# Decoder layer with mixture of experts: experts 62 and 63 joined by one-hot products in PSUM

## The chip, the cores and the metric

One core of a Trainium2 chip runs one decoder layer. The metric is device time in microseconds for one execution. The profiled execution is one such run with the hardware profiler on; its span reaches from the first to the last instruction.

## The reference

320 tokens (256 of a prompt, 64 of eight short samples) of 1024 values pass a mixer block (RG-LRU heads beside spatial-gating heads, one input and one output projection) and then a mixture of 64 experts with 8 chosen per token, plus one shared expert. What matters here is the end:

```python
hid = silu(einsum('nd,edf->nef', x, exp_w_gate)) * einsum('nd,edf->nef', x, exp_w_up)
routed = einsum('nef,efd->nd', hid * gates[..., None], exp_w_down)
x = x + g_f * (routed + shared)          # g_f: a gate row per sequence
y = rmsnorm(x, final_norm_g)
```

`gates` is zero for the experts that a token did not choose. Everything is float32.

## The kernel before

The mixer block and the routing take roughly the first quarter of the span. Then the 64 experts pass one after the other. The weights of an expert are 1 MB each for gate, up and down; SP issues their loads into four rotating slots (`gu`, `dn`), each as soon as `gu_done` or `y_ready` says that its slot is free (`load_gu`, L361 and L362; `load_dn`, L368). Only the rows of the tokens that chose the expert are computed, at most 128 of them, in two blocks of 64; the second block, and a second gather and scatter, are left out where the expert has no more than 64 tokens (`is_full`).

For each expert e, in this order of dependence:

- POOL gathers the token rows from HBM by index, three experts ahead (`gather`, L547), and TensorE turns them (`turn_x`, L1087 and L1091); VectorE and ScalarE move them out of banks 2 and 3 (L1627, L744).
- TensorE multiplies by gate and up (`gate_up`, L1115), into bank 0 or 1.
- ScalarE makes silu and a copy (`gates`, L751, L752), VectorE their product (`hidden`, L1634), TensorE turns it in bank 4 (`turn_h`, L1132), VectorE copies it (`ht`, L1641).
- TensorE multiplies by down (`down`, L1151) into banks 5 and 6; VectorE and ScalarE scale each row by its token's gate while they move it to `yo` (`y0`, L1648; `y1`, L761).
- POOL adds the rows to an accumulator in HBM by an indirect DMA with addition (`scatter`, L565, L571, or an empty DMA, L575, for a missing second half). Even experts go to accumulator 0, odd ones to accumulator 1. The scatter of expert e waits for that of e - 2, and so do the copies into the `yo` buffer that both use.

Each engine runs its own list, written by hand in `body`: TensorE does gate/up of e, then turns hid of e - 1, turns x of e + 1 and multiplies down of e - 1. After the last pass it turns hid of 63 and does its down. The shared expert's part has been multiplied by g_f and added to `x` long before, in passes 10 to 15 (`shared_sum`, L1563, L1564).

An expert that had more than 128 tokens would need further rounds. These stand in the program inside an `If` on each engine (`more_rounds`), and are jumped over here.

The end: POOL waits until all scatters have landed (`scatters_landed`) and raises `routed` (L613). SP then issues six loads (L438) that bring both accumulators into `xn` and `sh`, token tile by token tile (tiles of 128, 128 and 64 tokens). VectorE adds them, multiplies by `gmod` (the rows of g_f) and adds `x` (L1738, L1740, L1742), ScalarE squares and sums (L820), VectorE and ScalarE make the reciprocal root (L1714, L1716, L822), VectorE scales by it and by the final gain (`out`, L1718), and SP writes the tile (L444). VectorE does `out` of a tile behind the three sums of the next tile. The final gain is loaded by SP right behind the last weights (L416).

## Time and profile before

| | us |
|---|---|
| median of 3 runs | 778.68 (777.18 to 780.59) |
| the profiled execution | 780.85 |
| its span | 778.8 |
| TensorE busy in the span | 689.0 (88%) |
| VectorE, ScalarE, POOL busy | 329.9, 222.6, 304.9 |
| mean granted clock of TensorE | 0.969 |

Busy time counts an engine's compute instructions; a TensorE that is busy need not be at its peak. The page divides the span into 40 equal slices and gives for each the busy share in tenths:

```profile
PE   4999999998999999999999999997899878988910
DVE  4161668378544424443333433333334334233326
ACT  4034602132233311232223323232223223223202
POOL 0050112114155644356436544464446554363220
PEclk9999999999999999999999999999999999999975
DMA  8997999864799999999999999999999999999752
```

A slice is 19.5 us. The last three hold the last weights, the last products and the end described above.

### The profile page before, as it was taken

Reading aid. Unit: us, or ns where it says so; the run is one execution under the profiler, and the core shown is the slowest. Engines: PE = TensorE matmul, PEld = TensorE weight load, DVE = VectorE, ACT = ScalarE, POOL = GpSimd, SP = SyncE. Lnnn points to the kernel's source line nnn. Section 1 sums busy time; section 2 is a strip of 40 time slices with the busy share of each in tenths; the row PEclk is TensorE's granted clock in tenths of the full one; section 3 lists DMA queues with packets and bytes.
Section 4 is the critical chain, followed back from the end, with each engine's and each line's share of the span. In section 5 each row is a group of like instructions: output and inputs, shape, how many; then the busy total and the mean of one; then the engine's idle time right before and its main releaser. Section 6 shows DMA issues by size and latency. Waiting matters only on the chain.

```text
span 778.8 us, 14944 instructions
## 1 busy us (share of the span) xinstructions
PE 689.0 (88%) x5081; PEld 386.2 (50%) x5082; DVE 329.9 (42%) x613; ACT 222.6 (29%) x380; POOL 304.9 (39%) x322
## 2 busy tenths in 40 slices
PE   4999999998999999999999999997899878988910
PEld 3666556454555554455555565553455434544500
DVE  4161668378544424443333433333334334233326
ACT  4034602132233311232223323232223223223202
POOL 0050112114155644356436544464446554363220
PEclk9999999999999999999999999999999999999975
DMA  8997999864799999999999999999999999999752
GB/s 354 424 334 284 370 408 362 357 248 164 257 345 375 397 411 393 390 392 389 398 380 387 395 396 398 391 404 404 412 414 395 394 405 412 402 400 402 280 145 86
DMA packets 59517, 279.49 MB, mean 359 GB/s; under 512 B 19027, under 2 KB 19391, under 8 KB 32072
## 3 DMA queue, kind: packets, MB, share of 16 engines
q1 hardware_dynamic: 36112, 252.72, 79.9%
q0 software_dynamic: 23136, 25.28, 13.5%
q10 hardware_dynamic: 216, 0.79, 0.3%
q8 instruction: 32, 0.52, 0.3%
q14 instruction: 21, 0.17, 0.1%
HBM read 272.83 MB, written 26.30 MB: 384 GB/s over the span
## 4 chain that ended last, share of the span: by engine, by line
PE 70%; DMA 19%; DVE 5%; issue 2%; SPq 1%; ACT 1%; POOL 0%; POOLq 0%; DVEq 0%; ACTq 0%
PE bank L1115 31%; PE bank L1151 15%; DMA gu<-in_exp_w_up 14%; PE bank L856 4%; PE bank L874 4%; PE bank L977 4%; PE bank L1091 3%; DMA gu<-in_lru_in_w 3%; PE bank L844 2%; PE bank L1132 2%; PE bank L1208 1%; DMA sh<-acc_rows 1%; PE bank L1087 1%; PE bank L877 1%; PE bank L1060 1%
## 5 line engine op out<-in xcount | busy, mean ns | idle before, releaser
L1115 PE MATMUL bank<-gu,et 128*64 128x256 f32 x2480 | 289.3, 387 | 23.6 <-DMA gu<-in_exp_w_up 19.2
L1115 PEld LDWEIGHTS bank<-gu,et 128*64 128x64 f32 x2480 | 183.3, 139 | 145.0 <-issue 69.5
L565 POOL DMA_INDIRECT acc_rows<-et,idx x64 | 104.1, 1627 | 239.2 <-DVE et L1648 141.1
L1151 PE MATMUL bank<-dn,et 128*64 128x512 f32 x632 | 149.7, 602 | 12.3 <-issue 10.1
L1641 DVE COPY et<-bank 128x256 f32<-128x256 f32 x64 | 27.2, 424 | 254.2 <-PE bank L1132 254.2
L751 ACT ACTIVATE et<-bank 64x512 f32<-64x512 f32 x64 | 37.9, 592 | 262.5 <-PE bank L1115 262.5
L1151 PEld LDWEIGHTS bank<-dn,et 128*64 128x64 f32 x632 | 40.4, 136 | 79.2 <-issue 79.2
L761 ACT ACTIVATE et<-bank,mb 128x512 f32<-128x512 f32 x64 | 44.0, 687 | 118.1 <-PE bank L1151 101.7
L1648 DVE TENSOR_SCALAR et<-bank,mb 128x512 f32<-128x512 f32 x64 | 48.1, 751 | 67.3 <-PE bank L1151 57.7
L1634 DVE TENSOR_TENSOR et<-et 64x512 f32<-64x512 f32 x64 | 67.8, 1060 | 0.4 <-ACT et L752 0.4
L575 POOL DMA_DIRECT2D small<-halfc x49 | 55.7, 1138 | 0.0
L1627 DVE COPY et<-bank 128x512 f32<-128x512 f32 x64 | 44.2, 691 | 12.8 <-PE bank L1091 11.9
L547 POOL DMA_INDIRECT et<-xn_rows,idx x32 | 35.9, 1122 | 33.3 <-DVE idx L1623 27.0
L874 PE MATMUL bank<-gu,xT 128*128 128x512 f32 x96 | 44.8, 616 | 0.0
L744 ACT ACTIVATE et<-bank 128x512 f32<-128x512 f32 x64 | 38.2, 597 | 4.4 <-PE bank L1091 2.1
L547 POOL DMA_INDIRECT xn<-xn_rows,idx x32 | 35.0, 1094 | 10.6 <-issue 9.7
L752 ACT ACTIVATE et<-bank 64x512 f32<-64x512 f32 x64 | 38.1, 595 | 1.6
L856 PE MATMUL bank<-xT,gu 128*128 128x320 f32 x128 | 35.5, 435 | 2.3 <-DVE xT L1308 1.2
L856 PEld LDWEIGHTS bank<-xT,gu 128*128 128x128 f32 x128 | 24.0, 190 | 12.9 <-DMA gu<-in_lru_in_w 1.8
L977 PE MATMUL bank<-gu,xT 128*128 128x512 f32 x64 | 28.2, 595 | 0.2 <-ACT xT L706 0.2
L555 POOL DMA_DIRECT2D small<-halfc x49 | 28.4, 579 | 0.0
L874 PEld LDWEIGHTS bank<-gu,xT 128*128 128x128 f32 x96 | 18.2, 196 | 20.4 <-issue 20.1
(290 smaller groups left out, 600.0 us busy)
## 6 DMA issues: line engine op xcount, KB each, us to landing
dn<-in_exp_w_down SPq DMA_DIRECT2D x64, 1024.0 KB, 23.6
gu<-in_exp_w_up SPq DMA_DIRECT2D x63, 1024.0 KB, 24.6
gu<-in_exp_w_gate SPq DMA_DIRECT2D x62, 1024.0 KB, 21.4
gu<-in_ada_rest SPq DMA_DIRECT2D x5, 2048.0 KB, 10.1
gu<-in_mix_w SPq DMA_DIRECT2D x3, 2048.0 KB, 13.9
mb<-in_ada_rest SPq DMA_DIRECT2D x3, 2048.0 KB, 11.6
gu<-in_lru_in_w SPq DMA_DIRECT2D x4, 1024.0 KB, 17.3
gu<-in_sgu_in_w SPq DMA_DIRECT2D x2, 2048.0 KB, 19.6
```

The lines of the kernel that those rows point to most:

```text
L547: pool.indirect_dma_start(xg[u % XB][:, 0, :], None, xn_half, bass.IndirectOffsetOnAxis(ap=idx[:, u, 0:1], axis=0), bounds_check=2 * T - 1 ...
L565: pool.indirect_dma_start(acc_rows[u % 2], bass.IndirectOffsetOnAxis(ap=idx[:, u, 0:1], axis=0), yo[:, u % 2, 0, :], None, bounds_check=2 ...
L575: pool.dma_start(skipped[:, U + u:U + u + 1], halfc[0:1, :]).then_inc(scattered[u % 2], 16)
L761: act.activation(yo[:, u % 2, 1, :], bank[6][:, :], ACT.Copy, scale=tt[:, bass.ds(i * U + u, 1), 1, 1]).then_inc(s["y1_evac"], 1)
L856: mm = pe.matmul(prj_bank(c)[:, 0:T], lru_w[k // 4][:, k % 4, col:col + P], xT[:, k, :], start=(k == 0), stop=(k == KT - 1))
L874: mm = pe.matmul(b[:, 0:width], xT[:, k, t0:t0 + n], w[:, k, :], start=(k == 0), stop=(k == KT - 1))
L977: mm = pe.matmul(b[:, :], xT[:, k, t0:t0 + n], w[c][:, k, :], start=(k == 0), stop=(k == KT - 1))
L1115: mm = pe.matmul(bank[u % 2][64 * c:64 * c + 64, b * FE:(b + 1) * FE], xt[:, b, k % 4, k // 4, :], w[c][:, k * FE:(k + 1) * FE], start=(k ...
L1151: mm = pe.matmul(bank[5 + b][64 * c:64 * c + 64, :], hT[:, b, j, :], dn[:, dslot(u), j * D + c * HALF:j * D + (c + 1) * HALF], start=(j == ...
L1627: dve.tensor_copy(xt[:, 0].rearrange("p k h n -> p (k h n)"), bank[2][:, :]).then_inc(s["xt0_evac"], 1)
L1634: dve.tensor_tensor(hid[0:64].rearrange("t b j p -> t b p j"), sg[0:64, :].rearrange("t (b p j) -> t b p j", b=2, j=2), up[0:64, :].rearra ...
L1648: dve.tensor_scalar(yo[:, u % 2, 0, :], bank[5][:, :], tt[:, bass.ds(i * U + u, 1), 0, 1], None, ALU.mult).then_inc(s["y0_evac"], 1)
```

## The change

- The scatters of experts 62 and 63 are gone. Their rows go to `yo` unscaled. VectorE builds for each of the two experts a matrix `tail_hot` that holds, for each of its up to 128 rows and each of the 320 tokens, the row's gate where the row is that token and zero elsewhere (`last_hots`, during the pass of expert 58, from token numbers that POOL writes once).
- TensorE sums in PSUM, for each token tile and each half of the columns: accumulator 0 and accumulator 1, each multiplied by the identity (`rows`), and `tail_hot` times `yo` for both experts (`expert`). That is eight products per tile.
- SP reads accumulator 0 as soon as the scatters up to expert 60 have landed, and accumulator 1 when the first read and the scatter of expert 61 have landed (`acc_read`). The load of the final gain moves behind both reads.
- TensorE turns hid of 62 ahead of gate/up of 63. The first two identity products (accumulator 0, tile 0) stand ahead of down of 63, which writes banks 7 and 0. The others stand behind it (`last_sums`).
- VectorE multiplies the sums in PSUM by `gmod` and adds `x`, for all three tiles (`fold`), and then does the three `out`s. `fold` stands in the `Else` of the second round's `If`. `gmod` gets the second half of the sample's rows once more on partitions 64 to 127 (an extra DMA on ScalarE's queue).
- ScalarE loads the table of the root ahead of the squares. Its silu no longer raises a semaphore of its own.
- Further rounds, if any, start from accumulators set to zero again.

```diff
...
+iota_tok = mbf[:, 1600:1600 + T]
+tail_hot = mbf[:, 1600 + T:1600 + 3 * T].rearrange("p (e t) -> p e t", e=2)
+TAIL = NE - 2
+Y_BANK = ((5, 6), (7, 0))
+SUM_BANK = ((2, 3), (1, 4), (5, 5))
 bank = [ctx.enter_context(nc.psum_tensor(f"bank{b}", [P, 512], F32)) for b in range(8)]
...
             load_gu(0, i, u)
             load_dn(0, *back(i, u))
     load_dn(0, NE // U - 1, U - 1)
+    def acc_read(b, dst):
+        for t, (t0, n) in enumerate(TILES):
+            sync.dma_start(dst[0:n, t, :], acc_rows[b][2 * t0:2 * (t0 + n), :].rearrange("(p h) n -> p (h n)", h=2)).then_inc(acc_back[t], 16)
+    sync.wait_ge(s["pre_done"], 6)
+    sync.wait_ge(scattered[0], 16 * TAIL)
+    acc_read(0, sh)
+    sync.wait_ge(s["xt_ready"], NE)
+    for t in range(3):
+        sync.wait_ge(acc_back[t], 16)
+    sync.wait_ge(scattered[1], 16 * TAIL)
+    acc_read(1, xn)
     sync.wait_ge(s["gu_done"], SLOTS + 1)
     sync.dma_start(gn[:, :], io["final_norm_g"].rearrange("(o n) -> o n", o=1).to_broadcast([P, D])).then_inc(s["gn_fin"], 16)
     sync.wait_ge(s["flags"], 1)
...
-
-    sync.wait_ge(s["routed"], 1)
-    sync.wait_ge(s["pre_done"], 6)
-    for t, (t0, n) in enumerate(TILES):
-        for b, dst in ((0, xn), (1, sh)):
-            sync.dma_start(dst[0:n, t, :], acc_rows[b][2 * t0:2 * (t0 + n), :].rearrange("(p h) n -> p (h n)", h=2)).then_inc(acc_back[t], 16)
     for turn, t in enumerate(FIN_ORDER):
         t0, n = TILES[t]
...
         for u in range(U):
             if not (last and u >= U - AHEAD):
                 gather(r, i + (u + AHEAD) // U, (u + AHEAD) % U)
-            if not (first and u == 0):
+            if not (first and u == 0 or r == 0 and last and u == U - 1):
                 scatter(r, i if u else i - 1, (u - 1) % U)
     def rounds(r):
...
         body(r, 0, first=True)
         with pool.Fori(1, NE // U - 1) as i:
             body(r, i)
+        if r == 0:
+            pool.wait_ge(s["tb_mm"], TOP)
+            pool.iota(iota_tok, allow_small_or_imprecise_dtypes=True, pattern=[[2, T]], base=-OOB, channel_multiplier=0).then_inc(s["iota_in"], 1)
         body(r, NE // U - 1, last=True)
-        scatter(r, NE // U - 1, U - 1)
+        if r:
+            scatter(r, NE // U - 1, U - 1)
     def scatters_landed(r):
         for b in range(2):
...
     def y1(r, i, u):
...
             act.wait_ge(scattered[u % 2], 16 * (e - u % 2))
         else:
             act.wait_ge(s["sh_hid"], 3)
+        if r == 0 and isinstance(e, int) and e >= TAIL:
+            b = bank[Y_BANK[e - TAIL][1]]
+            act.activation(yo[64:P, u % 2, 0, :], b[0:64, :], ACT.Copy).then_inc(s["y_part"], 1)
+            act.activation(yo[64:P, u % 2, 1, :], b[64:P, :], ACT.Copy).then_inc(s["y1_evac"], 1)
+            return
         act.activation(yo[:, u % 2, 1, :], bank[6][:, :], ACT.Copy, scale=tt[:, bass.ds(i * U + u, 1), 1, 1]).then_inc(s["y1_evac"], 1)
     def body(r, i, first=False, last=False):
...
                 act.wait_ge(s["gf_wrote"], 64)
                 act.dma_start(gmod[:, 0, :], mod_rows[0:1, 5 * D:6 * D].to_broadcast([P, D])).then_inc(s["gf_in"], 16)
                 act.dma_start(gmod[0:64, 1, :], mod_rows[1:NSEQ, 5 * D:6 * D].rearrange("q (o n) -> q o n", o=1).to_broadcast([NB, NT, D])).then_inc(s["gf_in"], 16)
+                act.dma_start(gmod[64:P, 1, HALF:D], mod_rows[1:NSEQ, 5 * D + HALF:6 * D].rearrange("q (o n) -> q o n", o=1).to_broadcast([NB, NT, HALF])).then_inc(s["gf_in"], 16)
             if first and r == 0 and u == 1:
                 spread_table(0)
             if not (last and u == U - 1):
...
     more_rounds(1)
+    act.activation(small[0:1, 59:60], ones[0:1, 0:1], ACT.Sqrt)
     for t in FIN_ORDER:
         n = TILES[t][1]
-        act.wait_ge(s["fin_sq"], 3 * t + 3)
-        act.activation(sqy[0:n, :], xn[0:n, t, :], ACT.Square, accum_out=fss[0:n, t:t + 1]).then_inc(s["fin_rs"], 1)
+        act.wait_ge(s["fin_sq"], t + 1)
+        act.activation(sqy[0:n, :], x[0:n, t, :], ACT.Square, accum_out=fss[0:n, t:t + 1]).then_inc(s["fin_rs"], 1)
         act.wait_ge(s["rs_in"], 2 + 2 * FIN_ORDER.index(t) + 2)
         act.activation(frs[0:n, t:t + 1], frs[0:n, t:t + 1], ACT.Sqrt).then_inc(s["fin_rs"], 1)
...
         e = r * NE + i * V + u
         pe.wait_ge(ld_dn[dslot(u)], 4 * (e - u % SLOTS) + 16)
         pe.wait_ge(s["ht_evac"], e + 1)
+        out = Y_BANK[0]
         if isinstance(e, int) and e == 0:
             pe.wait_ge(s["sh_hid"], 3)
+        elif r == 0 and isinstance(e, int) and e == NE - 1:
+            out = Y_BANK[1]
         else:
             pe.wait_ge(s["y0_evac"], e)
             pe.wait_ge(s["y1_evac"], e)
...
         def blocks(b):
             for j in range(2):
                 for c in range(2):
-                    mm = pe.matmul(bank[5 + b][64 * c:64 * c + 64, :], hT[:, b, j, :],
+                    mm = pe.matmul(bank[out[b]][64 * c:64 * c + 64, :], hT[:, b, j, :],
                                    dn[:, dslot(u), j * D + c * HALF:j * D + (c + 1) * HALF], start=(j == 0), stop=(j == 1))
             return mm
+        if r == 0 and isinstance(e, int) and e == NE - 1:
+            pe.wait_ge(s["pre_done"], 6)
+            pe.wait_ge(s["up_evac"], NE - 1)
         with pe.If(full):
             blocks(1)
         blocks(0).then_inc(s["y_ready"], 1)
...
         now = is_full(r, i, 0)
         before = None if first else is_full(r, i - 1, V - 1)
         for u in range(V):
+            end = r == 0 and last and u == V - 1
+            if end:
+                turn_h(r, i, u - 1, before)
             gate_up(r, i, u, now)
...
-            if before is not None:
+            if before is not None and not end:
                 turn_h(r, i if u else i - 1, (u - 1) % V, before)
...
             body(r, i)
         before = body(r, NE // V - 1, last=True)
         turn_h(r, NE // V - 1, V - 1, before)
+        if r == 0:
+            pe.wait_ge(s["xt0_evac"], NE)
+            pe.wait_ge(s["xt1_evac"], NE)
+            rows(0, 0)
         down(r, NE // V - 1, V - 1, before)
+    def sums(t):
+        n = TILES[t][1]
+        return [bank[SUM_BANK[t][c]][64 * c * (t // 2):64 * c * (t // 2) + n, :] for c in range(2)]
+    def rows(t, b):
+        n = TILES[t][1]
+        pe.wait_ge(acc_back[t], 16 * b + 16)
+        for c in range(2):
+            pe.matmul(sums(t)[c], ident[0:n, 0:n], (sh, xn)[b][0:n, t, c * HALF:(c + 1) * HALF], start=(b == 0), stop=False)
+    def expert(t, v):
+        t0, n = TILES[t]
+        pe.wait_ge(s["y_part"], 2 * v + 2)
+        pe.wait_ge(s["y0_evac"], TAIL + v + 1)
+        pe.wait_ge(s["y1_evac"], TAIL + v + 1)
+        for c in range(2):
+            mm = pe.matmul(sums(t)[c], tail_hot[:, v, t0:t0 + n], yo[:, v, c, :], start=False, stop=(v == 1))
+        if v:
+            mm.then_inc(s["fin_mm"], 1)
+    def last_sums():
+        pe.wait_ge(s["ohd_done"], FIRST + 4)
+        expert(0, 0)
+        pe.wait_ge(s["up_evac"], NE)
+        pe.wait_ge(s["ht_evac"], NE)
+        rows(1, 0)
+        rows(0, 1)
+        expert(0, 1)
+        rows(1, 1)
+        expert(1, 0)
+        expert(1, 1)
+        rows(2, 0)
+        rows(2, 1)
+        expert(2, 0)
+        expert(2, 1)
     rounds(0)
+    last_sums()
     most = pe.value_load(cnt_i[0:1, NE:NE + 1], min_val=0, max_val=T + SHIFTS - 1)
...
         dve.wait_ge(s["y_ready"], e + 1)
         if not (isinstance(e, int) and e < 2):
             dve.wait_ge(scattered[u % 2], 16 * (e - u % 2))
+        if r == 0 and isinstance(e, int) and e >= TAIL:
+            b = bank[Y_BANK[e - TAIL][0]]
+            dve.tensor_copy(yo[0:64, u % 2, 0, :], b[0:64, :]).then_inc(s["y_part"], 1)
+            dve.tensor_copy(yo[0:64, u % 2, 1, :], b[64:P, :]).then_inc(s["y0_evac"], 1)
+            return
         dve.tensor_scalar(yo[:, u % 2, 0, :], bank[5][:, :], tt[:, bass.ds(i * U + u, 1), 0, 1], None, ALU.mult).then_inc(s["y0_evac"], 1)
     def body(r, i, first=False, last=False):
...
             if late and u == 1:
                 index(r, 0, FIRST)
                 index(r, 0, FIRST + 1)
-            if not (first and u == 0):
+            if not (first and u == 0 or last and u == U - 1):
                 y0(*before)
             if half is not None:
                 shared_sum(half)
+            if last and r == 0 and u == 2:
+                last_hots()
+    def last_hots():
+        dve.wait_ge(s["iota_in"], 3)
+        for v in range(2):
+            for b in range(2):
+                rows = slice(64 * b, 64 * b + 64)
+                dve.tensor_scalar(tail_hot[rows, v, :], iota_tok[rows, :], tt[rows, TAIL + v, b, 0:1], tt[rows, TAIL + v, b, 1:2],
+                                  ALU.is_equal, ALU.mult).then_inc(s["ohd_done"], 1)
     def rounds(r):
         if r == 0:
...
         with dve.Fori(2, NE // U - 1) as i:
             body(r, i)
         body(r, NE // U - 1, last=True)
-        ht(r, NE // U - 1, U - 1)
+        if r:
+            y0(r, NE // U - 1, U - 2)
+            ht(r, NE // U - 1, U - 1)
+        else:
+            ht(r, NE // U - 1, U - 1)
+            y0(r, NE // U - 1, U - 2)
         y0(r, NE // U - 1, U - 1)
     def out(t):
...
         dve.wait_ge(s["rs_in"], 2 + 2 * turn + 1)
         dve.reciprocal(frs[0:n, t:t + 1], frs[0:n, t:t + 1]).then_inc(s["rs_in"], 1)
         dve.wait_ge(s["fin_rs"], 2 * turn + 2)
-        dve.scalar_tensor_tensor(xn[0:n, t, :], xn[0:n, t, :], frs[0:n, t:t + 1], gn[0:n, :], ALU.mult, ALU.mult).then_inc(s["out_done"], 1)
+        dve.scalar_tensor_tensor(xn[0:n, t, :], x[0:n, t, :], frs[0:n, t:t + 1], gn[0:n, :], ALU.mult, ALU.mult).then_inc(s["out_done"], 1)
+    def fold():
+        for t in range(3):
+            n = TILES[t][1]
+            dve.wait_ge(s["fin_mm"], t + 1)
+            for c in range(2):
+                at = 64 * c * (t // 2)
+                cols = slice(c * HALF, (c + 1) * HALF)
+                link(dve.tensor_tensor(sh[0:n, t, cols], bank[SUM_BANK[t][c]][at:at + n, :], gmod[at:at + n, t // 2, cols], ALU.mult))
+            dve.tensor_tensor(x[0:n, t, :], x[0:n, t, :], sh[0:n, t, :], ALU.add).then_inc(s["fin_sq"], 1)
     rounds(0)
     most = dve.value_load(cnt_i[0:1, NE:NE + 1], min_val=0, max_val=T + SHIFTS - 1)
...
+        if r == 1:
+            with dve.Else():
+                nl[0] = links
+                fold()
+    links = nl[0]
     more_rounds(1)
     dve.wait_ge(s["gn_fin"], 32)
-    for t, (t0, n) in enumerate(TILES):
-        w = xn[0:n, t, :]
-        dve.wait_ge(acc_back[t], 32)
-        dve.tensor_tensor(w, w, sh[0:n, t, :], ALU.add).then_inc(s["fin_sq"], 1)
-        dve.wait_ge(s["fin_sq"], 3 * t + 1)
-        dve.tensor_tensor(w, w, gmod[0:n, t // 2, :], ALU.mult).then_inc(s["fin_sq"], 1)
-        dve.wait_ge(s["fin_sq"], 3 * t + 2)
-        dve.tensor_tensor(w, w, x[0:n, t, :], ALU.add).then_inc(s["fin_sq"], 1)
-        if t:
-            out(t - 1)
-    out(2)
+    for t in FIN_ORDER:
+        out(t)
 
 _INS = ["x_prompt", "x_sample", "ada_b", "norm_ffn_g", "gate_r_w", "gate_i_w", "sgu_norm_g", "out_norm_g", "router_w", "router_bias", "exp_w_gate", "exp_w_up",
```

## Rows read from the trace of the kernel before

**Rows 1.** The page, chain that ended last, by line.

```profile
...
PE bank L1115 31%; PE bank L1151 15%; DMA gu<-in_exp_w_up 14%; PE bank L856 4%; PE bank L874 4%; PE bank L977 4%; PE bank L1091 3%; DMA gu<-in_lru_in_w 3%; PE bank L844 2%; PE bank L1132 2%; PE bank L1208 1%; DMA sh<-acc_rows 1%; PE bank L1087 1%; PE bank L877 1%; PE bank L1060 1%
...
```

**Rows 2.** Windows: us, busy us of each engine (instructions), PEclk, DMA share, GB/s.

```profile
...
700.00:710.00 10.00, 9.30 (x68) 4.90 (x66) 4.08 (x8) 3.94 (x7) 4.32 (x5) 0.98 1.02 413
...
748.00:749.00 1.00, 0.00 (x0) 0.00 (x0) 0.00 (x0) 0.00 (x0) 0.29 (x1) 0.60 0.78 66
...
```

**Rows 3.** The chain in order of time: start us, us, what.

```profile
...
747.15 3.31 DMA small<-halfc
...
750.52 0.33 SPq L438
...
```

**Rows 4.** Timeline of TensorE and VectorE: start us, us, engine, line [idle before].

```profile
...
714.03 5.36 PE L1115 MATMUL bank<-gu,et 128*64 128x256 f32 x32 [2.45 <-DMA gu<-in_exp_w_up]
...
730.95 1.07 DVE L1634 TENSOR_TENSOR et<-et 64x512 f32<-64x512 f32 x1
...
732.31 3.62 PE L1115 MATMUL bank<-gu,et 128*64 128x256 f32 x32
...
737.01 3.65 PE L1151 MATMUL bank<-dn,et 128*64 128x512 f32 x16 [0.69 <-issue]
...
740.60 0.34 PE L1132 MATMUL bank<-ident,et 64*128 64x64 f32 x2
...
742.15 1.94 PE L1151 MATMUL bank<-dn,et 128*64 128x512 f32 x8 [1.22 <-DVE et L1641]
...
```

**Rows 5.** Timeline of POOL at the scatter of expert 60.

```profile
...
724.28 1.63 POOL L565 DMA_INDIRECT acc_rows<-et,idx  x1 [8.72 <-DVE et L1648]
725.34 1.14 POOL L575 DMA_DIRECT2D small<-halfc  x1
```

**Rows 6.** DMA queues in 729 to 733.5 us, then in 733.6 to 736: packets, MB, share.

```profile
...
q0 software_dynamic: 175, 0.14, 17.5%
...
q1 hardware_dynamic: 74, 0.26, 26.3%
...
q0 software_dynamic: 1, 0.00, 0.0%
...
```

**Rows 7.** Timeline, landings of acc_rows from 700 us, DMA issues of the run (median landing).

```profile
...
753.15 0.95 SPq L438 DMA_DIRECT2D sh<-acc_rows  x1
...
DMA to landing us min/median/max: 3.3/7.8/10.6
...
acc_rows<-late SPq DMA_DIRECT2D x2, 1280.0 KB, 20.8
...
small<-halfc POOLq DMA_DIRECT2D x98, 0.0 KB, 8.9
...
```

**Rows 8.** Lines by shape: count, busy us, mean ns.

```profile
...
L1563 DVE TENSOR_TENSOR bank<-bank,gmod 128x512 f32<-128x512 f32 x4 | 2.8, 699 | 4.7 <-PE bank L1208 4.7
...
```

**Rows 9.** Lines by shape, TensorE.

```profile
...
L977 PE MATMUL bank<-gu,xT 128*128 128x512 f32 x64 | 28.2, 595 | 0.2 <-ACT xT L706 0.2
...
L983 PE MATMUL bank<-gu,xT 128*64 128x512 f32 x32 | 7.3, 598 | 0.0
...
```

**Rows 10.** Timeline of VectorE behind the reads.

```profile
...
756.73 1.23 DVE L1738 TENSOR_TENSOR xn<-xn,sh 128x1024 f32<-128x1024 f32 x1 [11.84 <-DMA sh<-acc_rows]
...
771.77 0.14 DVE L1714 TENSOR_SCALAR small<-small 128x1 f32<-128x1 f32 x1
...
774.18 1.28 DVE L1718 SCALAR_TENSOR_TENSOR xn<-xn,small,late 64x1024 f32<-64x1024 f32 x1 [0.27 <-ACT small L822]
...
```

**Rows 11.** Timeline of SP, and SP's waits: us in total, times, longest.

```profile
...
712.02 0.42 SPq L416 DMA_DIRECT2D late<-in_final_norm_g  x1
...
SPq L438 <- POOLq L613: 32.0, 1, 32.0
...
```

**Rows 12.** Lines by shape, VectorE and POOL.

```profile
...
L1405 DVE TENSOR_SCALAR dn<-bank 128x320 f32<-128x320 f32 x4 | 2.0, 492 | 5.8 <-PE bank L948 5.7
...
L521 POOL IOTA iota_s<- 128x128 f32 x1 | 0.5, 451 | 0.0
...
```

More of the change, by code:

```diff
@@ L431, in more_rounds @@
                         more_rounds(r + 1)
+                    if r == 1:
+                        sync.wait_ge(s["routed"], 1)
+                        acc_read(0, sh)
+                        acc_read(1, xn)
             more_rounds(1)
-            sync.wait_ge(s["routed"], 1)
-            sync.wait_ge(s["pre_done"], 6)
-            for t, (t0, n) in enumerate(TILES):
-                for b, dst in ((0, xn), (1, sh)):
-                    sync.dma_start(dst[0:n, t, :], acc_rows[b][2 * t0:2 * (t0 + n), :].rearrange("(p h) n -> p (h n)", h=2)).then_inc(acc_back[t], 16)
             for turn, t in enumerate(FIN_ORDER):
@@ L603, in more_rounds @@
                 with pool.If(most > r * ROUND):
+                    if r == 1:
+                        pool.wait_ge(s["zero_ready"], 2)
+                        for b in range(2):
+                            pool.dma_start(acc_rows[b].rearrange("(p a) n -> p a n", p=P),
+                                           yo[:, 0, 0, :].rearrange("p (o n) -> p o n", o=1).to_broadcast([P, 5, HALF])).then_inc(s["tok_written"], 16)
+                        pool.wait_ge(s["tok_written"], 80)
+                        for u in (0, 1, 2, 3):
+                            pool.dma_start(skipped[:, U + u:U + u + 1], halfc[0:1, :]).then_inc(scattered[u % 2], 16)
                     rounds(r)
@@ L607, in more_rounds @@
                     scatters_landed(r)
+                    if r == 1:
+                        pool.sem_inc(s["routed"], 1)
             rounds(0)
@@ L611, in _ @@
             more_rounds(1)
-            scatters_landed(0)
-            pool.sem_inc(s["routed"], 1)
         @block.scalar
@@ L1236, in more_rounds @@
                 with pe.If(most > r * ROUND):
+                    if r == 1:
+                        pe.wait_ge(s["fin_sq"], 3)
                     rounds(r)
@@ L1560, in shared_sum @@
                 if m == 0:
-                    dve.wait_ge(s["gf_in"], 32)
+                    dve.wait_ge(s["gf_in"], 48)
                 dve.wait_ge(s["sh_down_ready"], m + 1)
@@ L1674, in body @@
                         shared_sum(half)
+                    if last and r == 0 and u == 2:
[3 more added lines that the diff above has]
+                for v in range(2):
+                    for b in range(2):
+                        rows = slice(64 * b, 64 * b + 64)
+                        dve.tensor_scalar(tail_hot[rows, v, :], iota_tok[rows, :], tt[rows, TAIL + v, b, 0:1], tt[rows, TAIL + v, b, 1:2],
+                                          ALU.is_equal, ALU.mult).then_inc(s["ohd_done"], 1)
             def rounds(r):
```

23 lines of the change are left out of this document (20 added, 3 removed).

## The prediction

> **What bounds the kernel now.** I read first the page's chain and its slices, then the windows of the last 50 us, then the chain and the timeline of the tail. The reader is to see two stages. Up to 733 us the core streams weights: the DMA share is 1.02 and TensorE is nearly always busy (9.30 of 10 us) [rows 2], and the chain runs through TensorE and the landing of `gu` [rows 1]. Behind the last gate/up products (732 to 736) TensorE has only the down products of two experts, and after 742.15 + 1.94 = 744.1 us nothing [rows 4]. The tail is a sequence: evacuate, scatter expert 62 and then 63, wait until these land (750.5), let SP read both accumulators from HBM, add, multiply, add on VectorE, normalise, write [rows 3, 5, 7]. From the end of the last matmul to the end of the span that is 778.8 - 744.1 = 34.7 us. The change works on this tail.
>
> **Terms, in the time of the profiled execution** (780.85 us, span 778.8; the median shown is 778.68, so I carry only the difference over to it).
>
> *When the reads may start.* Before, they start at 750.52 [rows 3]. After, accumulator 0 may be read once expert 60's scatter has landed. It was issued at 724.28 and its empty second half at 725.34 [rows 5]; the packets of POOL's queue run 729 to 733.5, and one is left after 733.6 [rows 6]. So the first read starts at 733.6. Expert 61's scatter follows ten us behind 60's, in before at 734.2 and 735.3; with the 3.31 us that the empty half takes once the stream is over [rows 3] it is through at about 738.6. The second read waits in addition for the whole first read, which is later. The six loads of before took from 750.52 to 753.15 + 10.6 = 763.75, 13.2 us, so one set of three is 6.6 us, the first of them 3.3 us [rows 3, 7]. About 0.6 us of older traffic (26.3% of 2.4 us) is ahead [rows 6]. First set: 740.8. Second set: its first tile at 744.1, its last at 747.4. The upper bound for a set is the 10.6 us that the slowest single load took; I use 6.6, since a set moves half the bytes. The final gain's load, issued at 712.02 before [rows 11], now stands behind both: issued at about 741.5 it should land within the same 10.6 us, before 757, when it is first needed.
>
> *TensorE.* Turning hid of 62 ahead of gate/up of 63 costs 0.3 us and waits for nothing: VectorE has hid at 732.02, TensorE gets there at 732.5 [rows 4]. Gate/up 3.62 to 736.45, down of 62 (16 matmuls, 3.65) to 740.35, turning 0.3 to 740.65 [rows 4]. Then two identity products of tile 0. A 128-column product of 512 values was 28.2 us / 64 = 0.44 us; 0.46 with what lies between; two products in the two column halves run together (7.3 us / 32 = 0.23 each) [rows 9]. So a pair is 0.92 us, to about 741.9, and it stands where TensorE waited 1.2 us for hT before. Down of 63 therefore stays at 742.15 to 744.1. Behind it: seven pairs of tiles 0 and 1 at 0.92, and four pairs of tile 2 that run side by side at 0.46, 8.3 us in all. In order: expert 62 on tile 0 and the rows of tile 1 to 745.9, the second accumulator on tile 0 (landed 744.1) to 746.8, expert 63 (two copies of 512 columns on each of two engines, at the 0.70 us of a PSUM read on VectorE [rows 8], so by 745.5) to 747.7: tile 0 complete. Tile 1 at 750.5, tile 2 at 752.3. I keep the full clock, since no gap is longer than a microsecond; the mean clock from 748 to 749 was 0.60, the fall so at 748.2, four microseconds after the last matmul [rows 2].
>
> *VectorE.* After its last copy (745.5) it loads a value and branches, at about 745.8, over the whole body of the second round. In before this is covered by the wait for the reads (11.84 us idle [rows 10]). SP shows such a branch uncovered: its last issue ended at 712.44, its next wait began at 750.5 - 32.0 = 718.5 [rows 11], so 6.0 us with the value load, about 5 without, in the saturated stream. Bounds for the first product by the gates: 747.7 (tile 0 complete, branch hidden) and 745.8 + 5.1 = 750.9. I take 749.0, in between: the second read is in flight, but the queues are not as deep as at 712. The fold is per tile two products from PSUM (0.70 each) and one addition of 1024 columns (1.22), with gaps 2.7 us [rows 8, 10]; before it was three of 1.23 with gaps, 3.75 us [rows 10]. Three tiles: 749.0 + 8.1 = 757.1; TensorE stays ahead (750.5 against 751.7, 752.3 against 754.4).
>
> The three normalisations now stand behind all folds instead of between them. From 771.77 to 774.18 + 1.28 = 775.46 in before there are two of them, 1.8 us each, the square of the next tile beside the scaled product of the one before [rows 10]. Three: 5.5 us, to 762.6. From VectorE's last result to the end of the span: 778.8 - 775.46 = 3.35 us [rows 10]. ScalarE's table load moves ahead of the squares and was hidden before too. End: 762.6 + 3.35 = 765.95, against 778.8: 12.85 us less.
>
> *What I set at nothing.* The extra columns of the gate rows: one more DMA on ScalarE's queue early in the routed part, 0.13 MB in a stream of 413 GB/s [rows 2], 0.3 us; the stream, not ScalarE, sets the pace, and if that cover failed the issue would cost about what one of the reads costs SP (0.95 us at most [rows 7]). POOL's iota over 320 columns: 0.45 us for 128 [rows 12], so about 1.1, ahead of the gather of an expert three passes on; POOL sits idle 8.72 us ahead of a scatter [rows 5]. Four one-hot rows on VectorE at about 0.49 us [rows 12], 2.0 us in the pass of expert 58; the page gives VectorE 42% of the span, and a pass of about 8 us leaves it over 4. If the covers went, 1 to 2 us once. The final gain's 0.5 MB leave the stream, but its packets came after the last `gu`, so nothing is gained before 733. Two scatters less, on POOL and in HBM, only take what is counted above.
>
> *The skill beside two of these steps.* On the branch, the Trainium skill (Runtime: NRT & Kernel Launch, Instruction fetch mechanics) says that a taken branch to a target outside the loaded pages stalls until the page has been fetched. By this rule, the trace agrees on SP (5 to 6 us); it gives no price of its own, and if VectorE hid it the sum would be 1.3 us less. On the clock, the skill (TensorE: Matmul & The Clock Gate, Part 1) says that half rate is the default and only activity lifts it; that rule speaks for the first rival below.
>
> **Rivals.**
>
> *A. The reads come late, and TensorE with them.* For it: a single load took up to 10.6 us among the six [rows 7], and each tile needs the second accumulator. If a set takes 10.6 us: first set to 744.2, second set's tile 0 at 750.0, tile 1 and 2 at about 754.7. Tile 0 complete 751.9, tile 1 757.5, tile 2 759.3; fold 2 ends 762.9; end 771.75, so 7.0 less than before: 771.6. TensorE would then idle from 745.9 to 750, as long as it did before its fall at 748.2, and run at half. At 714 a pass at half clock took 5.36 instead of 3.62 us and was back at full behind it [rows 4]: 1.7 us more, 773.3; if the clock stays low to the end, 3.7 more, 775.3. Against it: half the bytes per set.
>
> *B. VectorE's branch is dear.* The trace only says that VectorE was at its next wait within 11.8 us [rows 10]. At that bound the first fold starts at about 757, everything else is ready, and the end is 757 + 8.1 + 8.85 = 773.95: 773.8. Against it: SP's 5 us in a fuller stream.
>
> *C. Slower than before.* TensorE now waits for the first read of accumulator 0 ahead of down of 63, which is queued behind it, with everything of the end. If expert 60's scatter landed as late as the writes of zeros did (20.8 us [rows 7]), at 746.1, tile 0 would be there at 749.4 and TensorE idle since 740.65, at half clock. Staying there as it did from 748.2 to the end: products and down to 755.4, tile 0 at 762.8, tile 1 at 768.3, tile 2 at 772.0, fold 774.7, end 783.6, so 783.4. It decides from a landing some 16 us after issue if the clock stays low, and only from about 750 us on if it recovers. Against it: the landing is read at 733.6, 8 to 9 us after issue, and the median of such small writes is 8.9 [rows 7].
>
> *D. It doesn't do what it says:* the end was set by something other than the scatters. The chain excludes most of it: the piece ahead of SP's first read is a scatter's landing, and that read is what VectorE waited for [rows 3, 10]. What remains is that added work in the last passes gives part back; that is in my range.
>
> **Numbers.** Forecast 0.63 (778.68 - 12.85 = 765.8); its own range is 763 to 769. A 0.20, B 0.08, C 0.04, and 0.05 for a return to the old time by several small losses. The range must take in the branch hidden and a baseline 1 us lower (762.5), and A with its lost clock (773.5). Faster or slower is told by 0.5%, 3.9 us: faster 0.91, same 0.05, slower 0.04.
>
> **What would show it.** Right: the first `sh<-acc_rows` issue near 733.6 and the first `xn<-acc_rows` near 741; no scatter after expert 61; down of 63 still ending near 744; TensorE's products over by 752.5 at full clock; VectorE's first product by the gates at 748 to 751; three folds of 2.7 us without a wait; 8.85 us from the last fold to the end. Wrong: TensorE idle over 4 us between the products (A), VectorE idle with tile 0 complete (B), TensorE idle ahead of the last down (C), or TensorE later than 732.5 at the last gate/up.

## The result, and the profile after

The changed kernel takes 774.5 us (median of 8 runs, 773.46 to 775.97) against 779.82 for the kernel before (8 runs beside them): a ratio of 0.994, interval 0.9928 to 0.9953. It is faster by 0.6%, 5.3 us, where 12.85 us were forecast, and 765.8 us and the range up to 773.5 were missed. The profiled execution of after took 774.54 us with a span of 772.8 us, 6.0 us less than the span of before.

The chain of waits of the profiled execution after, in order of time (start us, us, what), from the last products of experts 62 and 63 on:

```profile
737.88 3.43 PE bank L1191 x16
741.31 0.27 PE bank L1169 x2
741.58 1.91 PE bank L1290 x4
743.49 1.87 PE bank L1191 x8
745.36 1.92 PE bank L1298 x4
747.27 3.43 PE bank L1290 x8
750.71 1.72 PE bank L1298 x4
752.42 1.72 PE bank L1290 x4
754.14 3.43 PE bank L1298 x8
757.58 1.86 PE bank L1290 x8
759.44 1.89 PE bank L1298 x8
761.33 0.02 issue
761.35 0.69 DVE sh L1836
...
768.16 1.28 DVE xn L1827
```

Before, the chain of this stretch ran through the landing of a scatter, SP and a read [rows 3]. None of these is left in it: the change did what it says. In their place stands TensorE, without a break. L1191 are the down products, L1290 the identity products of the accumulators (`rows`), L1298 the one-hot products (`expert`). The last down ends at 745.36 and the last product of the groups at 761.33: 16.0 us, for which 8.3 us were forecast.

VectorE after, timeline (start us, us, engine, line, operation, in brackets the idle time ahead and what ended it):

```profile
746.12 0.69 DVE L1740 COPY et<-bank 64x512 f32<-64x512 f32 x1
752.46 1.42 DVE L1836 TENSOR_TENSOR sh<-bank,gmod 128x512 f32<-128x512 f32 x2 [5.65 <-PE bank L1298]
753.91 1.23 DVE L1837 TENSOR_TENSOR x<-x,sh 128x1024 f32<-128x1024 f32 x1
757.61 1.42 DVE L1836 TENSOR_TENSOR sh<-bank,gmod 128x512 f32<-128x512 f32 x2 [2.47 <-PE bank L1298]
...
761.35 1.41 DVE L1836 TENSOR_TENSOR sh<-bank,gmod 64x512 f32<-64x512 f32 x2 [1.06 <-PE bank L1298]
...
768.16 1.28 DVE L1827 SCALAR_TENSOR_TENSOR xn<-x,small,late 64x1024 f32<-64x1024 f32 x1 [0.27 <-ACT small L859]
```

Each of the three folds (L1836, L1837) waits for TensorE's last product of its tile, where the forecast had none of them wait for TensorE: the first was to come out of the branch later than tile 0, the others to follow it. In before the same place waited 11.84 us for a read [rows 10].

Two windows after, behind the last down (us; busy us and instructions of TensorE, its weight loads, VectorE, ScalarE, POOL; granted clock, DMA share, GB/s):

```profile
745.30:761.40 16.10, 16.01 (x46) 6.18 (x44) 6.64 (x9) 3.82 (x6) 0.00 (x0) 1.00 0.29 92
761.40:765.00 3.60, 0.00 (x0) 0.00 (x0) 3.23 (x6) 0.69 (x2) 0.00 (x0) 0.99 0.02 5
```

TensorE is busy 16.01 of 16.10 us at the full granted clock (1.00, so 2.4 GHz), while DMA does little. Neither late reads nor a low clock took the gain.

### The profile page after: what moved, and what is told of

Its sections match the earlier page's. It is cut to its first block, busy times and chain, and to the rows that moved or that the text cites. A ratio compares the mean times of both kernels' runs of the same rounds, so it can differ in the third digit from the quotient of the medians.

```text
span 772.8 us, 15041 instructions
## 1 busy us (share of the span) xinstructions
PE 705.4 (91%) x5129; PEld 391.6 (51%) x5130; DVE 329.5 (43%) x619; ACT 223.9 (29%) x383; POOL 300.4 (39%) x319
## 4 chain that ended last, share of the span: by engine, by line
PE 75%; DMA 18%; DVE 3%; issue 2%; ACT 1%; SPq 1%; POOL 0%; DVEq 0%; POOLq 0%; ACTq 0%
PE bank L1152 31%; PE bank L1191 15%; DMA gu<-in_exp_w_up 14%; PE bank L911 5%; PE bank L893 4%; PE bank L1014 4%; PE bank L1128 3%; DMA gu<-in_lru_in_w 3%; PE bank L881 2%; PE bank L1169 2%; PE bank L914 1%; PE bank L1254 1%; PE bank L1298 1%; PE bank L1290 1%; PE bank L1124 1%
## 5 line engine op out<-in xcount | busy, mean ns | idle before, releaser
L1152 PE MATMUL bank<-gu,et 128*64 128x256 f32 x2480 | 286.1, 383 | 25.1 <-DMA gu<-in_exp_w_up 21.2
L1152 PEld LDWEIGHTS bank<-gu,et 128*64 128x64 f32 x2480 | 181.4, 138 | 145.1 <-issue 68.4
L581 POOL DMA_INDIRECT acc_rows<-et,idx x62 | 101.1, 1630 | 232.5 <-DVE et L1742 137.7
L1191 PE MATMUL bank<-dn,et 128*64 128x512 f32 x632 | 149.7, 602 | 10.5 <-issue 9.7
L1191 PEld LDWEIGHTS bank<-dn,et 128*64 128x64 f32 x632 | 40.4, 136 | 78.1 <-issue 77.9
L1014 PE MATMUL bank<-gu,xT 128*128 128x512 f32 x64 | 28.2, 595 | 0.2 <-ACT xT L734 0.2
```

The source lines that it names most:

```text
L581: pool.indirect_dma_start(acc_rows[u % 2], bass.IndirectOffsetOnAxis(ap=idx[:, u, 0:1], axis=0), yo[:, u % 2, 0, :], None, bounds_check=2 ...
L1014: mm = pe.matmul(b[:, :], xT[:, k, t0:t0 + n], w[c][:, k, :], start=(k == 0), stop=(k == KT - 1))
L1152: mm = pe.matmul(bank[u % 2][64 * c:64 * c + 64, b * FE:(b + 1) * FE], xt[:, b, k % 4, k // 4, :], w[c][:, k * FE:(k + 1) * FE], start=(k ...
L1191: mm = pe.matmul(bank[out[b]][64 * c:64 * c + 64, :], hT[:, b, j, :], dn[:, dslot(u), j * D + c * HALF:j * D + (c + 1) * HALF], start=(j = ...
```

## The experiments

The theory (P) was that the prediction took the price of a matmul row for that of a product. The rivals of the first four runs were that VectorE's branch (B) or work added inside the expert loop (L) had taken the gain. These four runs shared 17 runs of before (778.48 us).

**half_width.** Every product of the groups takes 256 columns instead of 512.

```diff
-pe.matmul(sums(t)[c], ident[0:n, 0:n], (sh, xn)[b][0:n, t, c * HALF:(c + 1) * HALF], ...)
+pe.matmul(sums(t)[c][:, 0:FE], ident[0:n, 0:n], (sh, xn)[b][0:n, t, c * HALF:c * HALF + FE], ...)
-mm = pe.matmul(sums(t)[c], tail_hot[:, v, t0:t0 + n], yo[:, v, c, :], ...)
+mm = pe.matmul(sums(t)[c][:, 0:FE], tail_hot[:, v, t0:t0 + n], yo[:, v, c, 0:FE], ...)
```

> The changed kernel with every product of the tail (identity and one-hot) over 256 columns instead of 512, so that the other half of each sum is left out; nothing else differs. Theory P: the changed kernel's end is set by TensorE, because each float32 product of 512 columns is two MATMUL rows of 0.43 us and not one; at half width a product costs what the prediction had put down for it. Then the eleven groups behind the last down take about 8.3 us instead of 16.0, the identity pair ahead of it about 1.0 instead of 1.98, and VectorE becomes the bound (three folds of 2.7 us and the outs). Time some 6 to 7 us under the changed kernel's, 767.5 to 769, ratio to before about 0.985 to 0.987. Rival R (reads, VectorE's branch or ScalarE's branch set the end anyway): the products get shorter and the end moves by less than 2 us, 773 or more. Rival L (added work in the passes): same end as P for the tail, says nothing on the passes.

Measured: 769.28 us, ratio 0.987 (0.985 to 0.989), at the edge of what was expected. Its timeline on TensorE and on VectorE:

```profile
745.19 1.13 PE L1298 MATMUL bank<-et,mb 128*128 128x256 f32 x4
...
752.45 1.08 PE L1298 MATMUL bank<-et,mb 128*64 128x256 f32 x8
```

```profile
746.03 0.69 DVE L1740 COPY et<-bank 64x512 f32<-64x512 f32 x1
751.45 1.42 DVE L1836 TENSOR_TENSOR sh<-bank,gmod 128x512 f32<-128x512 f32 x2 [4.73 <-issue]
752.90 1.23 DVE L1837 TENSOR_TENSOR x<-x,sh 128x1024 f32<-128x1024 f32 x1
754.05 1.41 DVE L1836 TENSOR_TENSOR sh<-bank,gmod 128x512 f32<-128x512 f32 x2
```

The groups now take 8.3 us (745.19 to 752.45 + 1.08), just the figure that the forecast had for the full width. 5.2 us come back. The first fold starts at 751.45, behind 4.73 us in which VectorE waits for nothing that the profile shows, though tile 0 has been complete since 748.9. What stands there in the code is a value load and the branch; rare_last below, where the branch is near, has no such idle time. From there on the folds stand back to back, so VectorE is the bound. P is shown; B is real, but in the changed kernel it is hidden behind TensorE.

**no_acc1_products.** The identity products of the second accumulator are left out.

```diff
-                for c in range(2):
+                for c in range(2 if b == 0 else 0):
```

> The changed kernel without the six identity products of accumulator 1 (its rows are read and waited for, but left out of the sums). Theory P: TensorE's tail loses 2 x 1.72 + 0.9 = 4.3 us, VectorE's first two folds start 1.7 and 3.4 us earlier; the end comes 4.0 to 4.4 us earlier than in the changed kernel, about 770.3. Rival R (the arrival of accumulator 1 sets the sums): the waits are kept, so nothing moves, 774 to 775.

Measured: 771.94 us, ratio 0.990 (0.9875 to 0.9924). This gives 2.6 us by the medians, less than the 4.3 us that two pairs at 1.72 and one at 0.9 take on TensorE. Its VectorE timeline says why:

```profile
754.07 1.42 DVE L1836 TENSOR_TENSOR sh<-bank,gmod 128x512 f32<-128x512 f32 x2 [5.06 <-issue]
755.52 1.22 DVE L1837 TENSOR_TENSOR x<-x,sh 128x1024 f32<-128x1024 f32 x1
756.66 1.41 DVE L1836 TENSOR_TENSOR sh<-bank,gmod 128x512 f32<-128x512 f32 x2
758.11 1.23 DVE L1837 TENSOR_TENSOR x<-x,sh 128x1024 f32<-128x1024 f32 x1
759.26 1.41 DVE L1836 TENSOR_TENSOR sh<-bank,gmod 64x512 f32<-64x512 f32 x2
```

With two of seven full pairs gone the bound is VectorE again: its branch, then three folds without a wait. (This profiled execution is 3.4 us behind that of before as early as the first expert, and 4.1 at the last, so its starting times are not compared.)

**out0_early.** VectorE's normalisation of tile 0 (`out(0)`) stands between the first and the second fold instead of behind the third.

```diff
 for t in range(3):
+    if early and t == 1:
+        dve.wait_ge(s["gn_fin"], 32)
+        out(0)
...
-for t in FIN_ORDER:
+for t in FIN_ORDER[1:]:
     out(t)
```

> The changed kernel with the normalisation of tile 0 done between the folds of tiles 0 and 1, where VectorE waits for TensorE; no work is left out. Theory P: VectorE idles 2.4 us between fold 0 and fold 1 and about 1 us more before fold 2, so tile 0's normalisation (1.8 us behind ScalarE's square) is nearly free there and one third of the 5.5 us behind the last fold goes: about 1.8 us less than the changed kernel, 772.7. If VectorE rather than TensorE is the bound: no change.

Measured: 772.29 us, ratio 0.9911 (0.9891 to 0.993). It went as expected. `out(0)` runs from 756.06 to 757.96 in the gap that VectorE had ahead of the second fold, which starts at 757.88 without idle time; the last fold waits only 0.43 us for TensorE. Where TensorE is the bound, 1.8 us of VectorE's tail are had for nothing.

**loop_adds.** The kernel before, with only what the change adds inside the expert loop: the gate rows' DMA, POOL's iota, the four one-hot rows.

```diff
+act.dma_start(gmod[64:P, 1, HALF:D], mod_rows[1:NSEQ, 5 * D + HALF:6 * D]...).then_inc(s["gf_in"], 16)
+pool.iota(iota_tok, ..., pattern=[[2, T]], base=-OOB, channel_multiplier=0).then_inc(s["iota_in"], 1)
+if last and r == 0 and u == 2:
+    last_hots()
```

> The kernel before with only what the change adds ahead of the tail: the extra gate-row DMA on ScalarE's queue, POOL's iota and VectorE's four one-hot rows in the pass of expert 58; the tail is as before. Theory P with the prediction's covers: no change within 0.3 us, ratio 1.000. Rival L: in the two profiles gate/up of the last expert begins 1.9 us later in the changed kernel, 1.0 of it already at expert 0 and 1.3 more by expert 10, and if the added gate-row DMA (issued in the pass of expert 5) makes the latter, this kernel is 1 to 2 us slower than before, ratio 1.0015 to 1.0025, with the shift appearing between experts 5 and 11.

Measured: 780.17 us, ratio 1.0017 (1.0003 to 1.0031): slower by some 1.3 us. The expert passes, compared by the start of each `Silu`, run behind those of before by 0.28 us at expert 5, 1.26 at 11, 0.92 at 44 and 0.52 at 63. The growth falls between 241 and 281 us. ScalarE's waits in that window (what waited: us in total, times, longest), first of before:

```profile
ACT et L761 <- DMA small<-halfc: 3.3, 2, 1.8
```

and of loop_adds:

```profile
ACT et L768 <- DMA small<-halfc: 6.2, 3, 3.0
```

ScalarE waits longer for the scatter two experts back, once for 3.0 us. The likely reason is the gate rows' DMA, issued in front of that stretch; the next run moves it.

**late_gate.** The changed kernel, with that DMA issued in the last pass of the loop instead of the first, and the folds waiting for it.

```diff
-act.dma_start(gmod[64:P, 1, HALF:D], ...).then_inc(s["gf_in"], 16)
...
+if last and r == 0 and u == 1:
+    act.dma_start(gmod[64:P, 1, HALF:D], ...).then_inc(s["gf_in"], 16)
```

> The changed kernel with the added gate-row DMA (rows of g_f on partitions 64 to 127) moved from the pass of expert 5 to the pass of expert 57; no work is left out. Theory L: the DMA in the pass of expert 5 delays the landings of scatters and gathers around it while TensorE has no slack, and the 1.0 to 1.3 us lost between experts 5 and 11 stay to the end, as in all five profiles that have it. Then this kernel is about 1 us faster than the changed one, 773.5, and its profile shows a shift against before that does not grow between experts 5 and 11. Rival: the shift comes from elsewhere (other code, chance of the run), and nothing changes.

Measured: 774.58 us, ratio 0.9939 (0.9926 to 0.9953; before beside it 779.11). That is the changed kernel's ratio, not 1 us less. The shift between experts 5 and 11 did go: from 1.12 and 2.34 us in after to 0.28 and 0.20. It comes back behind expert 58 (0.22 us) and is 1.49 at expert 63, against 1.95. ScalarE's waits for scatters in 241 to 281 us sum to 6.6 us as in after (6.7), but the longest is 1.8 us instead of 3.2. All profiles agree on this: the six kernels with the DMA in that pass grow by 1.0 to 1.7 us between experts 5 and 11 and have a longest scatter wait of 2.7 to 3.2 us, the four with the late DMA move by 0.3 us at most, with 1.5 to 1.8. So the DMA did cause the growth in the loop, most likely by that one long wait, but the end did not follow it. What expert 63 loses behind expert 58 varies: sum_pool, rare_last and best have the late DMA too, and expert 63 is 0.49, 0.64 and 0.95 us behind before in them. One execution of each is profiled, so a shift of 1 us there can be that of the execution.

The last four runs ask whether the products can be cut without VectorE becoming the bound. Three share the runs of before with late_gate.

**sum_pool.** late_gate, with POOL adding the second accumulator to the first (`sh` + `xn`), so that each tile needs one identity pair instead of two and none stands ahead of the last down.

```diff
+for t in range(3):
+    pool.wait_ge(acc_back[t], 32)
+    pool.tensor_tensor(sh[0:n, t, :], sh[0:n, t, :], xn[0:n, t, :], ALU.add).then_inc(s["dl_mm"], 1)
```

> The changed kernel with late_gate's move, and with the two accumulators added to each other by POOL (three additions of 1024 columns) as their tiles land, so that TensorE has one identity product pair per tile instead of two and none ahead of the last down; no work is left out. Theory P: TensorE's groups behind the last down go from 16.0 to 13.1 us and start 1.5 us earlier, the first tile is complete at about 751.5 where VectorE comes out of its branch, the last at 757.7 instead of 761.3; VectorE becomes the bound with three folds (8 us) and three outs (5.5 us). POOL needs some 3 us per tile (1.0 us for 384 columns in the profile before), which fits. About 3.5 us less than the changed kernel with late_gate's 1 us included, 770.5 to 771.5. Rival (reads late or POOL slow: over 5 us per tile): TensorE waits for the sums and it is no faster than late_gate.

Measured: 771.43 us, ratio 0.9898 (0.9884 to 0.9912). As expected. POOL's three additions take 6.96 us from 744.04, 2.32 each, beside TensorE's one-hot products; TensorE ends 4.8 us earlier than in after, and the last fold starts at 756.56. Of the 4.8 us, 2.6 are the shorter groups (13.4 us instead of 16.0) and 0.8 the missing pair ahead of the down; the remaining 1.5 had this execution ahead of after's as early as expert 63, so the medians, 3.1 us apart, are the better measure.

**rare_last.** late_gate, with the three additions on VectorE and the branch turned round: the folds stand in the near path and the further rounds (rarely taken) behind it.

```diff
-with dve.If(most > r * ROUND):
+with (dve.If(most > r * ROUND) if r > 1 else dve.Else()):
...
+with dve.If(most < ROUND + 1):
+    fold()
+    outs()
```

> The changed kernel with late_gate's move, the accumulators added by VectorE (1.23 us per tile) instead of POOL, and on VectorE the further rounds placed in the Else, behind the fold and the normalisations, so that the usual path branches over nothing until its end; no work is left out. Theory B (VectorE's far branch costs 4.7 us and stood between its last copy at 746.8 and its first possible fold at 751.5): VectorE is free at about 746, adds the tiles as they land, and the first fold starts when TensorE has tile 0, about 751; end as in sum_pool, 770.5 to 771.5, VectorE with no gap before its first addition other than the landing. Rival: the far branch at the end is paid between the last result and the end of the span (3.35 us of output are there to hide it), 1 to 2 us more, 772 to 773.

Measured: 770.34 us, ratio 0.9887 (0.987 to 0.9904), 1.1% below before and the lowest median but that of half_width, which leaves work out. Its timeline on TensorE:

```profile
739.94 0.33 PE L1170 MATMUL bank<-ident,et 64*128 64x64 f32 x2
741.35 1.94 PE L1192 MATMUL bank<-dn,et 128*64 128x512 f32 x8 [1.08 <-DVE et L1727]
743.22 5.42 PE L1299 MATMUL bank<-et,mb 128*128 128x512 f32 x12
748.47 1.88 PE L1290 MATMUL bank<-sh,ident 128*128 128x512 f32 x4
750.19 1.88 PE L1299 MATMUL bank<-et,mb 128*128 128x512 f32 x4
751.90 1.88 PE L1290 MATMUL bank<-sh,ident 128*128 128x512 f32 x4
753.71 1.94 PE L1299 MATMUL bank<-et,mb 128*64 128x512 f32 x8
755.58 1.07 PE L1290 MATMUL bank<-sh,ident 64*64 64x512 f32 x4
```

and on VectorE:

```profile
748.12 2.35 DVE L1819 TENSOR_TENSOR sh<-sh,xn 128x1024 f32<-128x1024 f32 x2 [1.68 <-DMA xn<-acc_rows]
750.51 1.42 DVE L1839 TENSOR_TENSOR sh<-bank,gmod 128x512 f32<-128x512 f32 x2
...
753.82 1.42 DVE L1839 TENSOR_TENSOR sh<-bank,gmod 128x512 f32<-128x512 f32 x2 [0.64 <-PE bank L1290]
...
756.71 1.41 DVE L1839 TENSOR_TENSOR sh<-bank,gmod 64x512 f32<-64x512 f32 x2 [0.21 <-PE bank L1290]
```

The groups take 13.4 us instead of 16.0, VectorE waits 0.64 and 0.21 us for tiles 1 and 2, and no branch shows: the first fold follows the additions at once.

**sum_dve.** The additions on VectorE, the branch left far, the gate rows where the change has them.

```diff
+for t in range(3):
+    dve.wait_ge(acc_back[t], 32)
+    dve.tensor_tensor(sh[0:n, t, :], sh[0:n, t, :], xn[0:n, t, :], ALU.add).then_inc(s["dl_mm"], 1)
```

> The changed kernel with the accumulators added by VectorE ahead of its branch over the further rounds, which stays where it is; no work is left out. TensorE's work is that of sum_pool. Theory B: the additions end about 751, and the branch (some 4.7 us with the value's load) is then uncovered, so that the first fold starts at about 756 instead of 752.5; three folds, three outs: end 756 + 8.1 + 8.85 = 773, so 774 to 775, no better than the changed kernel although TensorE has 4 us less to do. If the branch costs little: 771.5.

Measured: 771.6 us, ratio 0.990 (0.9881 to 0.9918). The expectation with a dear branch was missed. Its VectorE timeline:

```profile
748.22 2.35 DVE L1818 TENSOR_TENSOR sh<-sh,xn 128x1024 f32<-128x1024 f32 x2 [0.59 <-DMA xn<-acc_rows]
753.09 1.42 DVE L1837 TENSOR_TENSOR sh<-bank,gmod 128x512 f32<-128x512 f32 x2 [2.52 <-PE bank L1289]
```

The additions end at 750.57, when the reads are over, and the first fold starts at 753.09. The profile names TensorE for these 2.52 us, but tile 0 was complete at 752.11, and in sum_pool a fold starts 0.1 us behind its tile, so the branch ended last. In half_width the idle time was 4.73 us. The DMA share then was 1.05 from 746.7 to 748 and 0.89 to 749, and 0.00 from 750 on; here it is 0.03 all through. That the price goes with what the DMA queues carry is the likely reason, but it isn't shown: how much of value load and branch lies under the last addition here can't be read from the trace, and no run changed the traffic alone.

**best.** POOL's additions, the folds in the near path, `out(0)` early, the late gate rows, and tile 0's groups first.

```diff
 expert(0, 0)
+expert(0, 1)
+rows(0)
 pe.wait_ge(s["up_evac"], NE)
 pe.wait_ge(s["ht_evac"], NE)
 expert(1, 0)
-expert(0, 1)
-rows(0)
 expert(1, 1)
```

> Joins what the runs showed: accumulators added by POOL, one identity pair per tile, tile 0's three product groups ahead of tile 1's, the usual path on VectorE without a far branch, tile 0's normalisation between folds 0 and 1, the gate-row DMA in a late pass; no work is left out. Theory P: tile 0 is complete after three groups behind the last down (3 x 1.72 us), about 748.4, where rare_last had it at 750.3; fold 0 and tile 0's normalisation (1.2 for the square, 1.8) fit before tile 1 is complete at 753.6; then fold 1, fold 2 and two normalisations, last result about 763.1 against 764.8 in rare_last: about 768.7, ratio 0.9865. Rival: POOL's additions (2.3 us each from 744.0) or the late branch at the end cost it again, and it stays at rare_last's 770.3.

Measured: 770.55 us, ratio 0.9901 (0.9882 to 0.992; before 778.16). A miss: 768.7 us was expected, and the rival's figure (770.3) came. The parts don't add up. Its timeline on POOL, TensorE and VectorE:

```profile
745.50 6.95 POOL L621 TENSOR_TENSOR sh<-sh,xn 128x1024 f32<-128x1024 f32 x3 [8.68 <-DMA xn<-acc_rows]
747.89 1.98 PE L1295 MATMUL bank<-sh,ident 128*128 128x512 f32 x4 [0.58 <-POOL sh L621]
749.98 1.42 DVE L1842 TENSOR_TENSOR sh<-bank,gmod 128x512 f32<-128x512 f32 x2 [4.84 <-PE bank L1295]
751.43 2.09 DVE L1843 TENSOR_TENSOR x<-x,sh 128x1024 f32<-128x1024 f32 x1
...
756.64 1.41 DVE L1842 TENSOR_TENSOR sh<-bank,gmod 128x512 f32<-128x512 f32 x2
```

With tile 0 asked for so early, TensorE waits 0.58 us for POOL's sum. VectorE's addition takes 2.09 us instead of the 1.22 it takes elsewhere, beside POOL's last addition. That makes `out(0)` late by as much, so that the second fold starts only at 756.64, though TensorE had tile 1 complete at 755.03. The intervals of sum_pool, rare_last, sum_dve and best overlap; which of the four is fastest is not settled, but each beats both kernels.

## Why the prediction was wrong

**The step that failed is the price of a product in "TensorE".** The prediction divided 28.2 us by the 64 rows of [rows 9] and called the 0.44 us "a 128-column product of 512 values". But 0.44 us is a row, and a float32 product is two rows. In after, one call of `rows` or `expert` issues two products and shows as x4, 1.98 us with its start, 1.72 us from one pair to the next; so 0.43 a row, 0.86 a product. In the two column halves a pair takes 0.93 us, not 0.46 (1.86 us for two pairs, `757.58`). Seven pairs at 1.72 and four at 0.93 are 15.8 us; measured 16.0, forecast 8.3. The code behind [rows 9] shows it: L977 issues 32 products (two tiles, two halves, eight blocks of 128), and the row says x64. So does [rows 4], which has "x16" for the down of expert 62; the prediction repeated it as "16 matmuls", where the code issues eight products. The Trainium skill (FP8 and Floating Point Precision, TensorE Precision Notes) says that true float32 takes four passes through the array; with one column a clock (TensorE: Matmul & The Clock Gate, Step-by-step: what each phase is for, also of the Trainium skill) that makes 4 x 512 columns, an estimate of 0.85 us at 2.4 GHz, and the trace agrees (0.86 us).

**Sum of the parts, in the profiled execution.** The last down ended at 745.36 instead of the forecast 744.1. Into these 1.3 us go 1.9 for the late start of the last gate/up (734.21 against 732.31) and 1.9 for the identity pair; the 0.69 and 1.22 us of idle time ahead of the two downs [rows 4] come off, and another 0.6, more than half of it the turn of expert 62, which now stands ahead of the gate/up. So the wait did not cover the pair at its true price. From the start of the turn (L1169, L1170) to that of the last down are 2.17 us in after (741.25 to 743.42) and 1.41 in rare_last, which has no pair there: 0.8 us of the pair shows, where the forecast had none. The late start itself is in part luck of the execution: in rare_last the same gate/up starts at 732.90. (Two intermediate times of the prediction, 740.35 and 741.9, come out 0.2 to 0.3 us above their own terms; nothing hangs on them, since the down was kept at 742.15.) The groups took 7.7 us more. TensorE was therefore through 9.0 us later than forecast (761.33 against 752.3). The forecast had the last fold wait for VectorE until 754.4, 2.1 us behind TensorE, and this slack was eaten first: last fold 761.35, 6.95 us late. From its start to the end of the span it is 11.45 us, against 11.55 forecast. So 12.85 - 6.95 + 0.1 = 6.0 us less than before, which is what the spans say.

Point by point:
- *The reads.* Right within 2 us. The first read was issued at 734.00 (forecast 733.6) and had landed at some 742.2 (734.00 + 1.38 for the three issues + 6.8 of waiting), 8.2 us behind its issue where 7.2 were forecast. Then it waited 0.4 us more for expert 61's scatter, forecast to be through at 738.6 and in fact some four microseconds later, and issued the second read at 742.68 (forecast 741). Nobody waited for that. Rival A's condition (10.6 us for a set) never came up. With the products cut, rare_last does wait for it, 1.68 us.
- *Full clock.* Right: 1.00 to the last product, and half only from 765 on, behind all TensorE work. Before, the fall came at 748.2, four microseconds after the last matmul [rows 2].
- *VectorE.* The fold was right in size (1.42 + 1.23, so 2.65 against 2.7 us); that it is the bound was wrong. The three normalisations and the end after them were right.
- *The branch.* The forecast gave 3.5 us from VectorE's last copy to the first fold (745.5 to 749.0), with 5.4 as its upper bound; half_width shows 4.73. So even at the forecast's price of a product it would have cost 1.2 us more: a second term set too low. In after it is hidden (5.65 us of idle time, ended by TensorE). Rival B had the mechanism, at a price more than double the measured one.
- *Rival C.* Did not come: TensorE never waits between 734 and 761.
- *Set at nothing.* Wrong in part: loop_adds costs 1.3 us (interval 0.2 to 2.4), where the text allowed 1 to 2 us if the cover went. The gate rows' DMA accounts for the shift inside the loop, not provably for the time: late_gate, which has it 52 experts later, is no faster than after.

## What to carry to other kernels

Before a trace row is used as a price, count the calls in the code that made it: in this kernel a float32 product is two rows, and a count that is double the loop's own ("x16" for eight calls) is the sign. When work moves into an engine that was idle, sum the whole new queue of that engine against the wait that it replaces; here 16 us of identity and one-hot products took the place of the wait for a landing, and adding the accumulators on another engine first gave back 3 to 4 us. When a shortened engine stops being the bound, look for the one that was hidden just behind it. VectorE's branch was: 4.73 to 5.06 us of idle time where it shows, under 5.65 us of waiting for TensorE in after.

## What the runs showed of the hardware

- POOL's addition from SBUF to SBUF held up VectorE's. VectorE's 128x1024 addition took 2.09 us beside POOL's in best, and 1.22 to 1.23 in every run where POOL was quiet; POOL's three took the same 6.95 us as in sum_pool (6.96), so only the one that came later paid. VectorE's products just ahead of that addition, with one operand in PSUM, took the usual 1.42 us beside POOL. POOL's third addition ended at 745.50 + 6.95 = 752.45, and 1.22 us behind that is 753.67; VectorE's ended at 753.52. The Trainium skill (SBUF — State Buffer, SBUF: two separate sides) says that a VectorE operation with two inputs in SBUF and a POOL operation that reads SBUF take the same pair of ports under an exclusive lock, and that the later one waits for the earlier to end; the trace agrees to 0.15 us.
- The same addition of 128x1024 float32 takes 2.32 us on POOL and 1.22 on VectorE.
- Behind a far branch and its value load VectorE stood idle for 4.73 us (half_width) and 5.06 us (no_acc1_products) with the second read and the final gain's load still under way at the start, and for 2.52 us (sum_dve) with quiet DMA queues. With the usual path placed next to the branch (rare_last) no idle time was left.
- One DMA of 0.13 MB issued into the weight stream at expert 5 lengthened ScalarE's longest wait for a scatter between 241 and 281 us from 1.5 to 1.8 us (five profiles) to 2.7 to 3.2 us (six profiles).
